# A decoder step: mLSTM's bias by selector and a mask behind the exponential, RWKV-7's state-free corrections in one go, and mixing blocks between mLSTM's thin products

## The chip, the cores and the metric

The kernel runs on one core of a Trainium2 chip. The metric is the device time of one execution in microseconds. TensorE does the matrix products ("products" below), VectorE and ScalarE the element-wise work, GpSimd (POOL) folds squares and issues DMAs, SyncE (SP) streams the weights.

## The reference

One inference step of a decoder trunk of two layers, in float32, for a prompt of 256 tokens and 8 samples of 4 tokens, 288 columns in all, with a model width of 1024. A layer is a token mixer, a cross-attention and a gated feed-forward part. The mixer projects the normed input, runs four branches of four heads (GLA, latent attention, RWKV-7, mLSTM) and mixes them under sigmoid gates:

```python
proj = h @ lp['w_in']
p_gla, p_mla, p_rwkv, p_mlstm, p_gate = _split_cols(proj, PROJ_SIZES)
...
branches = jnp.stack([o_gla, o_mla, o_rwkv, o_mlstm], axis=2)
up = jnp.einsum('btnc,ncd->btnd', branches, lp['w_branch'])
gates = jax.nn.sigmoid(p_gate.reshape(bsz, T, N_BRANCH, D_MODEL))
mixed = jnp.sum(gates * up, axis=2) @ lp['w_out']
```

mLSTM, in chunks, with `b` the sums of the log forget gates and `ib` the input gates:

```python
d = jnp.where(causal, b[..., :, None] - b[..., None, :] + ib[..., None, :], -jnp.inf)
m_t = jnp.maximum(b + m[..., None], jnp.max(d, axis=-1))
w_intra = jnp.exp(d - m_t[..., None]) * jnp.einsum('bhlk,bhsk->bhls', qb, kb)
```

RWKV-7 updates a state for each token by a delta rule: `S = S * w_t - (S kk_t) (kk_t a_t)^T + v_t k_t^T`, and reads `y_t = S r_t`, after a token shift of its projection. Each head's output is normed.

## The kernel before, in words

Everything is transposed: features on the 128 partitions, the 288 tokens in columns. Weights come as blocks of 128x128 through a ring of five slots of 16 blocks (`weight_ring`), in the order in which TensorE uses them. A product of one block with 288 columns is two instructions on TensorE in the profile. Each engine runs its own instruction stream, in the order written; semaphores join them. `wait` and `pe.wait_ge(*at(name))` wait for a stage, `step(..., name)` signals one. PSUM has eight banks: 0 to 5 for the branches, 6 and 7 for blocks that TensorE inserts between them.

Behind the projection the four branches follow each other on TensorE. Their chains of small products and element-wise steps would leave it waiting, so products that depend on nothing there are inserted: `fill(n)` the rest of the projection, `mix(until)` the mixing. Mixing is a list (`MIXING`) of 32 gate tiles of 8 products and 32 up tiles of 2, 320 products a layer; `mix(20)` continues the list up to product 20. A gate tile is a projection to a bank (6, but for the first), evicted by ScalarE through a sigmoid (`gate_out`; `later=True` copies it raw while another table is loaded, and `gates_made` applies the sigmoid then). An up tile is `w_branch` times a branch's output in bank 7; VectorE multiplies it by its gate and adds it to the sum (`up_out`). A tile waits until the one before it in its bank is read (`bank_free`). What is left of the list runs as one stream behind the branches (`mix(len(mixture))`), with the square and norm of the memory tokens between.

The part around the change, in TensorE's order: mLSTM's selectors (products over 4 partitions that spread rows of gate values) and turned keys; for each of four heads the bias of the exponential in a bank, as identity times a mask of 0 and -1e30 plus a selector product; q times k for two heads in banks 0 and 3, twice; numerators and denominators (`ml_num`) and the samples' state products, with left sides of 64 columns; a head norm (`ml_mean`, `ml_ss`); then RWKV-7: two low-rank products (`rw_lora`), norm of the keys (`rw_kks`), gate (`rw_gated`), bonus (`rw_bonus`), the pair matrices of 64x64 (`rw_pairs`), their inverses by ten levels (`rw_x`, `rw_y`), corrections (`rw_bg`), a loop over four chunks with the state (`rw_u`, `rw_ds`), the samples, and a head norm. `fence` makes TensorE wait for its own last product before it writes the same bank from another row of the array. VectorE's order has, between mLSTM's steps, the token shift of RWKV (`r_d`, `shifted(0..7)`) and the up tiles in turn.

The exponential reads the bias bank on ScalarE, three instructions a head; `weights(h)` on VectorE multiplies the result by q*k. GpSimd loads the memory tokens (`load_mem`) once RWKV's stores have landed and its output is made (`rw_done`); ScalarE squares them behind gate 20 (`MEM_SQUARES_AT`).

## Time and profile before

| what | value |
| --- | --- |
| median of 3 runs | 1768.76 us (1765.12 to 1772.4) |
| profiled execution | 1769.04 us, span of its records 1767.4 us |
| TensorE busy, products | 1695.5 us, 96% of the span, 10992 |
| VectorE busy | 577.4 us, 33% |
| ScalarE busy | 406.9 us, 23% |
| mean granted TensorE clock | 0.985 |

Busy products overlap and their ends are modelled, so 96% isn't the array at its peak. The granted clock is in parts of full speed. The rest of the execution, 1.6 us, lies around the span.

### The profile page before, as it was taken

Reading aid. Unit: us, or ns where it says so; the run is one execution under the profiler, and the core shown is the slowest. Engines: PE = TensorE matmul, PEld = TensorE weight load, DVE = VectorE, ACT = ScalarE, POOL = GpSimd, SP = SyncE. Lnnn points to the kernel's source line nnn. Section 1 sums busy time; section 2 is a strip of 40 time slices with the busy share of each in tenths; the row PEclk is TensorE's granted clock in tenths of the full one; section 3 lists DMA queues with packets and bytes.
Section 4 is the critical chain, followed back from the end, with each engine's and each line's share of the span. In section 5 each row is a group of like instructions: output and inputs, shape, how many; then the busy total and the mean of one; then the engine's idle time right before and its main releaser. Section 6 shows DMA issues by size and latency. Waiting matters only on the chain.

```text
span 1767.4 us, 27369 instructions
## 1 busy us (share of the span) xinstructions
PE 1695.5 (96%) x10992; PEld 1267.5 (72%) x10992; DVE 577.4 (33%) x1326; ACT 406.9 (23%) x909; POOL 125.5 (7%) x214
## 2 busy tenths in 40 slices
PE   7998999999999899999999989999999999999997
PEld 5676676678767677777766766766786676777775
DVE  1341565322033163330034316644120332533201
ACT  3231242131133231110132212422211333211101
POOL 1013000010010010000010040000000110000000
PEclk9999999999999999999999998999999999999999
DMA  9537241283447333433174272422733562343331
GB/s 356 175 118 263 108 120 51 75 324 142 144 183 293 123 105 139 143 133 125 61 257 170 82 274 97 122 72 70 314 133 143 212 264 99 120 143 139 128 119 50
DMA packets 63744, 273.54 MB, mean 155 GB/s; under 512 B 8449, under 2 KB 31426, under 8 KB 36354
## 3 DMA queue, kind: packets, MB, share of 16 engines
q1 hardware_dynamic: 50546, 208.57, 33.2%
q0 software_dynamic: 12512, 61.94, 9.3%
q8 instruction: 86, 1.41, 0.3%
q10 hardware_dynamic: 560, 1.30, 0.2%
q14 instruction: 40, 0.33, 0.1%
HBM read 262.58 MB, written 9.19 MB: 154 GB/s over the span
## 4 chain that ended last, share of the span: by engine, by line
PE 84%; DVE 4%; SPq 3%; issue 3%; DMA 2%; ACT 2%; ACTq 0%; POOL 0%; DVEq 0%; POOLq 0%
PE banks L820 42%; PE banks L849 16%; PE banks L771 5%; PE banks L827 5%; PE banks L878 5%; PE banks L804 4%; PE banks L768 2%; DVE work L1979 2%; SPq L611 2%; SPq L604 2%; PE banks L776 1%; PE banks L1507 1%; PE banks L1526 1%; DMA weight_ring<-in_w 1%; DVE squares L1988 1%
## 5 line engine op out<-in xcount | busy, mean ns | idle before, releaser
L820 PE MATMUL banks<-h_normed,weight_ring 128*128 128x288 f32 x1888 | 459.4, 406 | 1.1 <-ACT h_normed L1591 1.1
L820 PEld LDWEIGHTS banks<-h_normed,weight_ring 128*128 128x128 f32 x1888 | 358.6, 190 | 100.5 <-ACT h_normed L1591 1.5
L849 PE MATMUL banks<-h_normed,weight_ring 128*128 128x288 f32 x1024 | 280.3, 419 | 6.0 <-ACT values_by_token L1757 4.6
L849 PEld LDWEIGHTS banks<-h_normed,weight_ring 128*128 128x128 f32 x1024 | 191.4, 193 | 63.2 <-ACT values_by_token L1757 7.0
L820 PE MATMUL banks<-work,weight_ring 128*128 128x288 f32 (+1 forms) x960 | 226.8, 399 | 1.8 <-issue 1.8
L820 PEld LDWEIGHTS banks<-work,weight_ring 128*128 128x128 f32 x960 | 182.2, 190 | 46.1 <-issue 2.6
L1979 DVE TENSOR_TENSOR squares<-squares 128x288 f32<-128x288 f32 (+2 forms) x40 | 20.3, 509 | 329.3 <-ACT squares L1629 329.1
L804 PE MATMUL banks<-h_normed,weight_ring 128*128 128x288 f32 x448 | 116.6, 411 | 0.0
L1591 ACT ACTIVATE work<-banks 128x32 f32<-128x32 f32 (+8 forms) x152 | 59.7, 393 | 222.5 <-PE banks L771 54.7
L878 PE MATMUL banks<-h_normed,weight_ring 128*128 128x288 f32 x288 | 81.4, 444 | 19.7 <-DMA weight_ring<-in_w 13.7
L804 PEld LDWEIGHTS banks<-h_normed,weight_ring 128*128 128x128 f32 x448 | 82.4, 190 | 24.4 <-issue 4.3
L878 PEld LDWEIGHTS banks<-h_normed,weight_ring 128*128 128x128 f32 x288 | 60.1, 211 | 40.0 <-issue 16.8
L1629 ACT ACTIVATE squares<-banks 128x288 f32<-128x288 f32 x48 | 19.7, 411 | 264.3 <-PE banks L820 264.3
L1979 DVE TENSOR_TENSOR work<-work,banks 128x256 f32<-128x256 f32 (+4 forms) x156 | 57.2, 367 | 70.8 <-PE banks L820 52.5
L849 PE MATMUL banks<-o_branches,weight_ring 128*128 128x288 f32 x256 | 75.8, 424 | 0.5 <-DVE rwkv_projected L1979 0.4
L1958 ACT ACTIVATE work<-banks 128x256 f32<-128x256 f32 x40 | 15.4, 385 | 246.8 <-PE banks L820 246.7
L680 POOL TENSOR_TENSOR squares<-squares 128x288 f32<-128x288 f32 x42 | 35.1, 835 | 478.4 <-ACT squares L1619 478.3
L1985 DVE TENSOR_SCALAR work<-work,vectors 128x304 f32<-128x304 f32 (+1 forms) x48 | 20.8, 432 | 134.0 <-ACT work L1591 133.2
L771 PEld LDWEIGHTS banks<-work 64*64 64x64 f32 (+5 forms) x1712 | 42.3, 134 | 28.4 <-issue 17.0
L820 PE MATMUL banks<-rwkv_projected,weight_ring 128*128 128x288 f32 x256 | 62.4, 406 | 0.0
L771 PE MATMUL banks<-work 64*64 64x64 f32 (+6 forms) x1712 | 54.1, 230 | 8.1 <-DVE work L1979 5.4
L849 PEld LDWEIGHTS banks<-o_branches,weight_ring 128*128 128x128 f32 x256 | 48.7, 196 | 16.1 <-DVE rwkv_projected L1979 3.3
(307 smaller groups left out, 1647.6 us busy)
## 6 DMA issues: line engine op xcount, KB each, us to landing
weight_ring<-in_w SPq DMA_DIRECT2D x171, 1024.0 KB, 4.8
work<-in_pool SPq DMA_DIRECT2D x112, 144.0 KB, 4.5
work<-in_mem_k POOLq DMA_DIRECT2D x12, 1024.0 KB, 12.0
work<-in_mem_v POOLq DMA_DIRECT2D x12, 1024.0 KB, 9.5
work<-in_pool POOLq DMA_DIRECT2D x64, 144.0 KB, 3.8
weight_ring<-in_pool SPq DMA_DIRECT2D x48, 144.0 KB, 3.0
projected<-in_mem_k POOLq DMA_DIRECT2D x4, 1024.0 KB, 24.8
projected<-in_mem_v POOLq DMA_DIRECT2D x4, 1024.0 KB, 6.4
```

Source lines behind the costliest of these rows:

```text
L604: return [(p, eng.value_load(pages[0:1, b * PAGES + p:b * PAGES + p + 1], min_val=0, max_val=POOL - 1)) for p in range(PAGES) if p % 4 in ...
L611: eng.dma_start(kv[b][p % 4][:, p // 4, :], src).then_inc(S(f"{full}{b}"), 16)
L680: ins = nc.gpsimd.tensor_tensor(SQ[:, 0, :], SQ[:, 0, :], SQ[:, k, :], ALU.add)
L768: return mm(out, lhs, rhs, start=False, stop=True, skip_group_check=True)
L771: return mm(out, lhs, rhs, start=True, stop=True, skip_group_check=True)
L804: last = mm(ps[:, BANK[g], 0:N], block_of(t[2] + k), H[:, k, :], start=k == 0, stop=k == KD - 1)
L820: last = mm(ps[:, bank, 0:width], block_of(first + k), rhs(k), start=k == 0, stop=k == n - 1)
L827: last = mm(ps[0:a.shape[1], bank, :], a, four, start=k == 0, stop=k == n // 4 - 1)
L849: last = mm(ps[:, BANK[g], 0:N], block_of(t[2] + k), H[:, k, :] if t[0] == "gate" else O[:, 2 * n + k, :], start=k == 0, stop=k == t[3] - 1)
L878: return mm(ps[:, BANK[g], 0:N], block_of(t[2] + k), H[:, k, :], start=k == 0, stop=k == KD - 1)
L1591: step(A(out, in_, ACT.Copy), signal)
L1979: step(v.tensor_tensor(out, a, b, op), signal)
```

## The change

Four things. (1) The bias is a selector product alone, of 288 columns, and no longer holds the mask; ScalarE takes the exponential of it, and VectorE takes the minimum of that with a matrix of ones and zeros, before it multiplies by q*k. Heads 2 and 3 have their q*k in banks 4 and 5 instead of 0 and 3, and wait for the exponentials there instead of the weights. The waits for turned keys are finer (`ml_k01`, `ml_k2`). (2) `mix` is called at more places between mLSTM's products, with smaller steps, and its limits from there on are 8 to 12 higher; three gate tiles instead of one follow the first up tile, and ScalarE's and VectorE's order follows. Six of the eight token shifts and two up tiles move on VectorE. (3) RWKV-7's products that need no state, `r_tt` times `r_bv`, are done for all four chunks ahead of the loop, into two halves of bank 0; `rw_bg` writes the two halves of a tile to two banks and has no fence. (4) The sample tokens of RWKV-7 get a bank each, and their wait moves behind the mixing.

```diff
-    MIXING += [("up", *_dn)] + [("gate", *_m) for _m in (MIX[_k + 2:_k + 3] if _k < 4 else MIX[_k + 2:_k + 5] if _k == 4
-                                                       else MIX[_k + 4:_k + 5])]
+    MIXING += [("up", *_dn)] + [("gate", *_m) for _m in (MIX[2:5] if _k == 0 else MIX[_k + 4:_k + 5])]
...
-MADE_LATER = (0, 1, 4, 6, 7)
+MADE_LATER = (0, 1, 2, 5, 7)
...
-        RW_BG = ((4, 5), (2, 3), (0, 1))
-        RW_TOKENS = ((4, 5), (0, 1), (0, 0))
+        RW_BG = ((4, (5, 0)), (2, (3, 1)), (0, (1,)))
+        RW_TOKENS = ((4, 5), (0, 1), (0, 1))
...
+                        mix(18 + 2 * hp)
...
-                    mix(20)
-                    pe.wait_ge(*at("ml_k"))
+                    mix(22)
...
                     for hp in range(2):
+                        for h in (2 * hp, 2 * hp + 1):
+                            pe.wait_ge(*at(("ml_k01", "ml_k2", "ml_em", "ml_em")[h]))
+                            sel = C("sel_h", 4 * P, 4)[:, h * P:(h + 1) * P]
+                            put(ps[:, (4, 5, 1, 2)[h], 0:N], sel, l_nm[0:4, 0:N]).then_inc(S("ml_b"), 1)
+                        mix(24 + 2 * hp)
                         if hp:
-                            pe.wait_ge(*at("ml_em"))
-                        for h in (2 * hp, 2 * hp + 1):
-                            bias = ps[:, (4, 5, 1, 2)[h], :]
-                            sel = C("sel_h", 4 * P, 4)[:, h * P:(h + 1) * P]
-
-                            put(bias[:, 0:128], ident, C("bias_m", 416)[:, 0:128])
-                            add(bias[:, 256:416], ident, C("bias_m", 416)[:, 256:416])
-                            add(bias[:, 0:256], sel, l_nm[0:4, 0:TP])
-                            add(bias[:, 256:416], sel, l_nm[0:4, P:N]).then_inc(S("ml_b"), 1)
-                        if hp:
-                            mix(24)
-                            pe.wait_ge(*at("ml_w", 2))
-                        pair = [(ps[:, 3 * odd, :], PR[64 * odd:64 * odd + 64, MK + hp, :], PR[64 * odd:64 * odd + 64, MQ + hp, :])
-                                for odd in range(2)]
+                            pe.wait_ge(*at("ml_e", 2))
+                        else:
+                            pe.wait_ge(*at("ml_k"))
+                        pair = [(ps[:, ((0, 3), (4, 5))[hp][odd], :], PR[64 * odd:64 * odd + 64, MK + hp, :],
+                                 PR[64 * odd:64 * odd + 64, MQ + hp, :]) for odd in range(2)]
...
-                        mix(22 + 4 * hp)
+                    mix(32)
...
+                    mix(34)
                     for b in range(NB):
+                        if b == 4:
+                            mix(36)
...
-
-                    pe.wait_ge(*at("ml_em"))
+                    mix(37)
+
+                    pe.wait_ge(*at("ml_vb"))
...
-                    mix(28)
+                    mix(40)
...
+                    mix(42)
...
-                    mix(36)
+                    mix(48)
...
-                    mix(46)
+                    mix(52)
...
-                    mix(56)
+                    mix(64)
...
-                    mix(66)
+                    mix(74)
...
-                    mix(74)
+                    mix(84)
...
-                    mix(82)
+                    mix(92)
...
-                            if i == 2 and two:
-                                pe.wait_ge(*at("rw_tokc", 5))
...
                     def rw_x_samples():
                         pe.wait_ge(*at("rw_off", 11))
+                        pe.wait_ge(*at("rw_tokc", 6))
...
-                        for s in chunks_of(i):
-
-                            if s.start:
-                                fence(last)
-                            for h, r, hp in halves:
+                        for h, r, hp in halves:
+                            for bank, s in zip(gt, chunks_of(i)):
                                 c = hp * n + s.start
-                                last = put(ps[r, gt, c:c + m], r_tok[i][s, 0, h * 64:(h + 1) * 64], r_tt[i][s, h, 0:m])
+                                put(ps[r, bank, c:c + m], r_tok[i][s, 0, h * 64:(h + 1) * 64], r_tt[i][s, h, 0:m])
...
-                    mix(92)
+                    mix(98)
                     rw_pairs(1)
-                    mix(102)
+                    mix(108)
...
                         rw_x(level)
-                        mix(104 + 2 * level)
+                        mix(110 + 5 * level // 2)
                         if level in RW_LAST:
                             rw_y_last(level)
                         else:
                             rw_y(level)
                             rw_y(level + 1)
-                        mix(106 + 2 * level)
+                        mix(min(113 + 5 * level // 2, 132))
...
-                    mix(124)
+                    mix(136)
+                    for i in range(2):
+                        pe.wait_ge(*at("rw_bgc", i + 1))
+                        for h in range(4):
+                            for s in chunks_of(i):
+                                mm(ps[s, 0, i * 256 + h * 64:i * 256 + (h + 1) * 64], r_tt[i][s, h, :], r_bv[i][s, h * 64:(h + 1) * 64],
+                                   start=i == 0 and h == 0, stop=True, skip_group_check=True).then_inc(S("rw_u0"), 1)
...
-                        pe.wait_ge(*at("rw_bgc", i + 1))
                         if c:
                             pe.wait_ge(*at("rw_st", c))
-
-                        for h, r, hp in halves:
-                            hc = slice(h * 64, (h + 1) * 64)
-                            last = mm(ps[s, 0, hc], r_tt[i][s, h, :], r_bv[i][s, hc], start=h == 0, stop=c == 0,
-                                      skip_group_check=True)
                         for odd in ((c % 2, 1 - c % 2) if c else ()):
                             if odd != c % 2:
                                 fence(last)
+                            else:
+                                pe.wait_ge(*at("rw_u0", 16))
                             for h, r, hp in halves[odd::2]:
-                                last = add(ps[s, 0, h * 64:(h + 1) * 64], r_gt[i][r, hp, s], r_st[r, hp, :])
-                        last.then_inc(S("rw_u"), 1)
-                        mix(126 + 4 * c)
+                                last = add(ps[s, 0, i * 256 + h * 64:i * 256 + (h + 1) * 64], r_gt[i][r, hp, s], r_st[r, hp, :])
+                        if c:
+                            last.then_inc(S("rw_u"), 1)
+                        mix(138 + 4 * c)
...
-                        mix(128 + 4 * c)
+                        mix(140 + 4 * c)
...
-                        for a, b, i, n in ((0, 256, 0, P), (256, 384, 1, P), (384, 416, 2, NS)):
-                            step(A(l_w[0:n, h, a:b], ps[0:n, (4, 5, 1, 2)[h], a:b], ACT.Exp, bias=l_gw[0:n, i * 8 + h:i * 8 + h + 1]),
-                                 "ml_e" if i == 2 else None)
+                        for a, b, q, i, n in ((0, 256, 0, 0, P), (256, 384, P, 1, P), (384, 416, TP, 2, NS)):
+                            step(A(l_w[0:n, h, a:b], ps[0:n, (4, 5, 1, 2)[h], q:q + b - a], ACT.Exp,
+                                   bias=l_gw[0:n, i * 8 + h:i * 8 + h + 1]), "ml_e" if i == 2 else None)
+                    raw_gates.append(gate_out(later=True))
...
-                    gate_out()
...
-                    raw_gates.append(gate_out(later=True))
                     tables(SIGMOID)
                     gates_made(*raw_gates)
+                    gate_out()
...
+                        gt, second = gt[0], gt[-1]
...
-                            copy(r_gt[i][:, :, 0:n], ps[:, gt, 0:2 * n].rearrange("p (a b) -> p a b", a=2), "rw_bgc")
+                            for s, bank in zip((slice(0, CH), slice(CH, P)), (gt, second)):
+                                copy(r_gt[i][:, :, s], ps[:, bank, 0:2 * n].rearrange("p (a b) -> p a b", a=2)[:, :, s],
+                                     "rw_bgc" if s.start else None)
...
-                    gate_out()
...
-                        if level == 5:
+                        if level in (1, 5):
...
-                        wait("rw_u", c + 1)
-                        copy(r_u[s, :], ps[s, 0, 0:256], "rw_uc")
+                        if c:
+                            wait("rw_u", c)
+                        else:
+                            wait("rw_u0", 16)
+                        copy(r_u[s, :], ps[s, 0, c // 2 * 256:c // 2 * 256 + 256], "rw_uc")
...
                     rw_level(10)
+                    gate_out()
                     rw_bv_gt(2)
+                    wait("rw_u", 4)
+                    copy(r_x[2][:, 0:2, 0:NS], ps[:, 4:6, N:N + NS], "rw_uc")
                     gate_out()
-                    wait("rw_u", 5)
-                    copy(r_x[2][:, 0:2, 0:NS], ps[:, 4:6, N:N + NS], "rw_uc")
                     wait("rw_ut")
                     copy(r_u[0:NS, :], ps[0:NS, 1, 0:256], "rw_utok")
-                    gate_out()
...
+                               .broadcast_to([n, nh, 64]), MUL, {1: "ml_k01", 2: "ml_k2"}.get(i) if h0 or i == 1 else None)
...
+                        qk = ps[:, (0, 3, 4, 5)[h], :]
+                        tt(l_w[:, h, 0:384], l_w[:, h, 0:384], C("mask_m", 416)[:, 0:384], MIN)
+                        tt(l_w[0:NS, h, 384:416], l_w[0:NS, h, 384:416], C("mask_m", 416)[0:NS, 384:416], MIN)
...
-                    tt(r_d, RE[:, :, 0:EXT - 1], RE[:, :, 1:EXT], SUB)
                     weights(0)
                     weights(1)
-                    for hp in range(2):
-                        spread(l_vb, 64 * hp, VT[0:NS, 2, 256 + hp * P:256 + (hp + 1) * P])
                     wait("load_ml", 32)
                     tt(l_nq.rearrange("p a (b t) -> p a b t", b=NB), l_qw.rearrange("p a (b t) -> p a b t", b=NB),
                        l_n0.rearrange("p a (b o) -> p a b o", o=1).broadcast_to([P, 2, NB, TS]), MUL)
                     weights(2)
                     weights(3)
-                    for j in range(8):
-                        shifted(j)
+                    for hp in range(2):
+                        spread(l_vb, 64 * hp, VT[0:NS, 2, 256 + hp * P:256 + (hp + 1) * P], "ml_vb" if hp else None)
+                    tt(r_d, RE[:, :, 0:EXT - 1], RE[:, :, 1:EXT], SUB)
+                    shifted(0)
...
+                    shifted(1)
                     up_out()
...
+                    for j in range(2, 8):
+                        shifted(j)
+                    up_out()
...
-                    up_out()
...
+                    up_out()
...
+    m[:, 0:128] = m[:, 256:384] = row <= col
+    m[:, 128:256] = 1.0
+    m[:NS, 384:416] = same4 & (r4 <= c4)
+    put("mask_m", m)
```

## Rows read from the trace of the kernel before

**Rows 1.** Windows, six stretches of layer 0: us, busy of engines, clock, DMA
```profile
193.70:211.95 18.25, 16.85 (x101) 12.51 (x101) 11.28 (x22) 7.36 (x17) 0.00 (x0) 1.00 0.41 171
211.95:230.07 18.12, 17.74 (x204) 13.52 (x205) 14.12 (x26) 1.98 (x4) 0.00 (x0) 0.72 0.01 2
230.07:261.70 31.63, 29.23 (x122) 21.53 (x120) 22.61 (x40) 17.89 (x27) 3.22 (x6) 1.00 0.47 136
261.70:298.64 36.94, 34.61 (x705) 25.94 (x705) 24.06 (x54) 9.56 (x23) 0.00 (x0) 1.00 0.25 88
298.64:322.21 23.57, 23.07 (x308) 16.95 (x309) 3.96 (x12) 3.65 (x10) 0.00 (x0) 1.00 0.14 47
322.21:353.44 31.23, 28.20 (x256) 19.63 (x255) 14.39 (x25) 7.20 (x20) 1.33 (x3) 1.00 0.20 71
```

**Rows 2.** Windows: the first two stretches of layer 1
```profile
1069.35:1089.45 20.10, 19.90 (x100) 14.58 (x100) 11.28 (x22) 7.36 (x17) 0.00 (x0) 0.83 0.37 157
1089.45:1107.44 17.99, 17.89 (x205) 13.46 (x206) 14.12 (x26) 1.98 (x4) 0.00 (x0) 0.72 0.01 2
```

**Rows 3.** Windows: two microseconds of layer 0's second stretch
```profile
222.00:224.00 2.00, 2.00 (x39) 1.96 (x35) 2.00 (x1) 0.00 (x0) 0.00 (x0) 0.50 0.04 8
```

**Rows 4.** TensorE's waits, both layers: us in total, times, longest us
```profile
PE banks L771 <- DVE work L1979: 5.4, 12, 0.6
...
PE banks L849 <- ACT values_by_token L1757: 4.6, 6, 1.0
...
PE banks L771 <- ACT work L1778: 2.5, 2, 1.3
...
PE banks L771 <- DVE work L1991: 1.5, 3, 0.8
...
PE banks L776 <- ACT work L1591: 1.5, 2, 0.7
...
PE banks L771 <- DVE work L1988: 0.8, 2, 0.6
```

**Rows 5.** The chain that ended last, one piece: start, us, what
```profile
354.67 46.56 PE banks L849 x192
```

**Rows 6.** Timeline of TensorE, layer 0: start, us, what, idle before
```profile
199.51 0.49 PE L771 MATMUL banks<-constants 128*128 128x128 f32 x2 [0.76 <-DVE work L1991]
...
202.69 1.10 PE L771 MATMUL banks<-projected 64*128 64x256 f32 x12
...
223.91 6.32 PE L849 MATMUL banks<-h_normed,weight_ring 128*128 128x288 f32 x16
...
276.72 1.24 PE L849 MATMUL banks<-o_branches,weight_ring 128*128 128x288 f32 x4
...
277.89 1.16 PE L771 MATMUL banks<-work 64*64 64x64 f32 x64
...
298.64 2.50 PE L771 MATMUL banks<-work 64*64 64x64 f32 x64 [0.34 <-DVE work L1979]
...
302.23 0.67 PE L1395 MATMUL banks<-work 64*64 64x64 f32 x8
```

**Rows 7.** Timeline of VectorE, layer 0
```profile
211.93 6.43 DVE L1988 SCALAR_TENSOR_TENSOR squares<-work,vectors,rwkv_projected 128x256 f32<-128x256 f32 x16
...
246.82 0.46 DVE L1979 TENSOR_TENSOR rwkv_projected<-banks,values_by_token 128x288 f32<-128x288 f32 x1 [0.20 <-PE banks L849]
...
254.25 1.07 DVE L1988 SCALAR_TENSOR_TENSOR work<-squares,vectors,work 128x288 f32<-128x288 f32 x2
```

**Rows 8.** VectorE's groups by form, 193 to 262 us: busy, mean ns
```profile
L1979 DVE TENSOR_TENSOR work<-work 128x576 f32<-128x576 f32 x8 | 6.1, 758 | 1.0 <-ACT work L1802 0.8
...
L1988 DVE SCALAR_TENSOR_TENSOR work<-banks,work 128x384 f32<-128x384 f32 x4 | 2.2, 558 | 3.1 <-PE banks L771 3.1
```

**Rows 9.** Timeline of GpSimd, layer 0
```profile
361.13 0.54 POOL L596 DMA_DIRECT2D work<-in_mem  x1 [6.88 <-DMA out_shift_ps<-work]
```

**Rows 10.** DMA issues: KB each, median us to landing
```profile
work<-in_mem POOLq DMA_DIRECT2D x2, 1024.0 KB, 6.1
```

More of the change, by code:

```diff
@@ L1447, in _ @@
                     last.then_inc(S("rw_ut"), 1)
-                    mix(168)
+                    mix(178)
                     pe.wait_ge(*at("rw_utc"))
@@ L1460, in _ @@
                     last.then_inc(S("rw_ds"), 1)
-                    mix(172)
+                    mix(182)
                     pe.wait_ge(*at("rw_yc"))
@@ L1876, in _ @@
                     tables(SIGMOID)
-                    for k in range(18, len(MIX)):
+                    for k in range(19, len(MIX)):
                         gate_out()
@@ L2450, in _ @@
                     tt(O[:, 4:6, :], r_t, r_g, MUL, "rw_done")
-                    for k in range(15, len(MIX)):
+                    for k in range(16, len(MIX)):
                         up_out()
```

55 lines of the change are left out of this document (26 added, 29 removed).

## The prediction

> **What bounds the kernel now.** I read the stretches first [rows 1, 2]. TensorE is busy in nearly all of each one between the first gates of mLSTM (193.70 us) and the last head norm of RWKV-7 (353.44 us): 16.85 of 18.25 us, 17.74 of 18.12, and so on, while VectorE has 14.12 of 18.12 at most. So a microsecond of TensorE's work taken out, or of its waits, is a microsecond of time, as long as the other engines' chains keep up. Second, the granted clock in the same rows: 1.00 nearly everywhere, but 0.72 in the stretch with mLSTM's numerators in both layers, and 0.83 in layer 1's stretch before it. It isn't idleness: a slice in the middle is 2.00 of 2.00 us busy at a clock of 0.50 [rows 3]. Third, the waits: small ones, none over 1.3 us here [rows 4]. Fourth, what a mixing block costs: in the pure stream at the end of a layer 192 instructions take 46.56 us [rows 5], so 0.2425 us each and 0.485 us for one product of two instructions; at the low clock 16 of them took 6.32 us against 3.88 (223.91 us, [rows 6]).
>
> I number six stretches by the rows of layer 0: 1 (from 193.70), 2 (211.95), 3 (230.07), 4 (261.70), 5 (298.64), 6 (322.21 to 353.44). They hold 10, 10, 46, 40, 18 and 36 products of mixing, counted from the limits given to `mix`; afterwards, by the same borders, 16, 16, 44, 40, 20 and 34. So 186 products instead of 176 are done at the last head norm and 10 fewer remain for the stream behind it: 4.85 us that only move. The sum leaves them out.
>
> **Stretch 1: bias by selector.** Two heads' bias, eight products, takes from 199.51 to 202.69 us [rows 6], 3.18 us; four heads about 6.3. What remains is one product of 288 columns a head; at 0.485 us that is 1.94. **-4.3 us a layer.** VectorE gets eight new minima: 128x384 at 0.56 us by the nearest row [rows 8], and 32x32 at about 0.2, so 3.0 us in all. They lie in the time of the exponentials and of q*k, since they start once an exponential is there, and VectorE's long difference and its two spreads, which stood before and between the weights, move behind them. If that cover were gone, the 3.0 us would stand on the path; I expect the fourth weight ready about 1 us before TensorE asks. The waits stay: 0.76 and 0.6 now in layer 0 [rows 4, 6], afterwards some 0.7 for the first turned keys (two products of mixing now cover them instead of four), 0.2 for the next, and 0.5 where a mixing block needs bank 6, which ScalarE empties only behind twelve exponentials. Nothing in layer 0; layer 1 has hardly any of these waits, being slowed by its clock (see there).
>
> **Pieces.** mLSTM gets 14 insertions of mixing where it had 8. One of four instructions takes 1.17 us (276.72 to 277.89, [rows 6]) and not 0.97, since the thin product behind it starts late. Behind long pieces I see about half of that, so I take 0.15 for six more: **+0.9 a layer**; bounds 0 and 1.2.
>
> **Clock.** Stretch 2 is 18.12 us at 0.72, so 5.1 us of full speed were not granted; 2.4 of them are seen in the one piece above. I take 4.8 in each layer. Stretch 1 of layer 1 is 20.10 us at 0.83 against 18.25 at 1.00 in layer 0 for the same work, say 2. Before each fall TensorE did thin products for several microseconds without mixing. Where thin products alternate with a microsecond of mixing, as in stretch 4 (1.17 and 1.16 us in turn, [rows 6]), the clock is 1.00 [rows 1]. After the change stretches 1 and 2 are about 45% mixing, in pieces of 0.5 to 3 us. So I take the clock as given back: **-11.6 us in both layers**; the other bound is nothing. The Trainium skill ("TensorE: Matmul & The Clock Gate", Part 1) has idle time as what throttles the array, with 1.2 and 2.4 GHz as its two states; here the 0.50 is the lower one, but it came with the engine busy, so the trace and that account differ. By that account, filling a stretch without idle time gives nothing back and the gain is 11.6 us smaller.
>
> **Stretch 2** otherwise: the wait of 0.4 for a bank in front of the first up-block goes, **-0.4 a layer** (an estimate from the bank's earlier release). The reciprocal stays, under more mixing.
>
> **Stretch 3: order on VectorE.** Six of the eight token shifts (6.43 us for all, so 4.8, [rows 7]) move behind the mean, ahead of the state update (four instructions of about 0.7 by the 0.76 of 576 elements, [rows 8], and four small ones: 3.8). RWKV's first products wait for that state. From the centred h on, VectorE needs 4.8 + 0.5 + 3.8 = 9.1 us, TensorE about 1 us until the square is there and 14 products, 7.9 in all: a wait of 1.2. Later, the up-block that VectorE takes behind `rw_clamped` is now the last of the ten products issued there; before, it had been done by about then. From it to `rw_bp` VectorE needs 8.5 us (246.82 to 255.32, [rows 7]); TensorE has one stage and ten products over it, 5.9: a wait of about 2.8. Next VectorE has one up-block and seven instructions of 0.76, 6.0 us, against TensorE's 5.0: a wait of 0.9. With 0.5 elsewhere that is 5.4, against 2.4 now (1.3, 0.6 and 0.6 a layer, [rows 4]): **+3.0 a layer**; bounds 0 and 4.
>
> **Stretch 4.** Six waits for VectorE a layer make 2.7 us, none over 0.6 [rows 4]; four of them, about 0.45 each, stand ahead of a level, and get a third product in front of them: **-1.8 a layer**; bound nothing, if VectorE's adds and masks then set the pace of a level.
>
> **Stretch 5.** Without its fences, the 32 products of `rw_bg` should take what 32 take in a level: 1.16 instead of 2.50 us, **-1.3**. The state-free corrections take 0.67 us in each of four chunks [rows 6]; all at once some 0.7, while the three later chunks keep a part as the start-up of their state products: **-1.0**. Each of the 16 products now signals its end; the Trainium skill (the same page, "The cost: per-tile semaphore tail") gives 26 ns for each such signal, by which they would take 0.4 more and the sum be 0.8 larger; no row of this kernel shows a product train that signals at each step. ScalarE's two copies more lie under the four products inserted there. Bounds for both: nothing, if the waits for ScalarE's copies take their place.
>
> **Stretch 6.** The wait of 0.75 for the last tokens goes (they get another bank); of the three for a gate's eviction, 2.3 us a layer, the one of 0.6 is counted in stretch 3, one of 0.8 goes by ScalarE's new order, and one of 1.0 becomes one for VectorE's spread [rows 4]: **-1.5 a layer**; bound nothing.
>
> **Behind it.** The memory tokens are requested at 361.13 us [rows 9] and land 6.1 us later [rows 10], 13.8 after the last head norm. ScalarE waits for them behind gate 20, now only 16 products, 7.8 us, behind that norm instead of 26. It is held until they are there, and bank 6 with it: by two gates later TensorE has caught up with about 1.5 us of it in layer 0, where a store delayed the request, and 0.3 in layer 1. **+1.8** in all; bounds 0 and 5.
>
> **Sum**, both layers: bias -8.6, pieces +1.8, clock -11.6, bank -0.8, stretch 3 +6.0, stretch 4 -3.6, stretch 5 -4.6, stretch 6 -3.0, memory tokens +1.8: -22.6; and +1.2 for the waits that layer 1's stretch 1 gets back at full clock: -21.4. The profiled execution took 1769.04 us, within 0.02% of the median. Predicted 1747.6.
>
> **Rivals.** *All as above:* 1747.6, own range 1742 to 1753, chance 0.50. *The clock still falls:* the identity products that filled the array are gone, and products over four partitions remain; layer 1 fell behind just those. Against it speaks stretch 4. Then 11.6 less is gained and 1.2 not lost: 1758. Chance 0.25. *RWKV's part does nothing:* the waits of stretches 4 to 6 are set by VectorE and ScalarE and only change their names; 11.2 is lost: 1758.8. For it: nearly all of them name those engines. Chance 0.10. *The waits of stretch 3 don't grow* and the memory tokens come in time: 7.8 more, 1739.8. Chance 0.10. *Slower:* the clock falls all through mLSTM, in stretches 1 and 2 of both layers. Half the clock doubles 15.5 us of mixing and perhaps 8 of thin work a layer: up to +46 in all, near 1794. It decides from 30 us on, two thirds of that. For it: layer 1 already falls in both stretches. Against: layer 0 holds 1.00 through stretch 1 with less mixing. Chance 0.05.
>
> **Range and chances.** A difference of 0.5%, 8.8 us, is about the least that a measurement of this kernel tells from no change. 1738 to 1760 leaves out the slow case and a third of the two at 1758. Faster by over 0.5%, under 1760: 0.50 + 0.10 + two thirds of 0.35, 0.83; within it 0.12; slower 0.05.
>
> **What would show it.** Right: a granted clock of 1.00 in stretches 1 and 2 of both layers; a wait of about 2.8 us for VectorE at the bonus product and of 1.2 at RWKV's first products; no wait of 0.4 in the levels; 1.2 us for `rw_bg`. Wrong: 0.50 of the clock in those stretches; ScalarE or VectorE named in waits of over 2 us among mLSTM's weights; or waits of TensorE for the weight ring, since blocks are wanted earlier.

## The result, and the profile after

The changed kernel takes 1758.19 us (median of 15 runs, 1755.23 to 1765.46) against 1768.78 before (15 runs): a ratio of 0.9945, 95% interval 0.9934 to 0.9957. That is 10.6 us less, half of the 21.4 that were forecast. The time lies in the range and a hair from the rival "the clock still falls" (1758). The profiled execution took 1762.54 us and is one of the slower ones. Helper lines moved by one to six, so L771, L849, L1979, L1988 and L1991 are now L772, L850, L1985, L1994 and L1997.

The windows of the six stretches of layer 0, and the first three of layer 1; the number behind POOL's is the granted clock:

```profile
194.33:211.68 17.35, 16.53 (x88) 11.20 (x89) 9.89 (x27) 8.64 (x20) 0.00 (x0) 1.00 0.43 180
211.68:231.90 20.22, 20.22 (x218) 14.04 (x218) 14.04 (x17) 2.37 (x4) 0.00 (x0) 0.83 0.16 54
231.90:266.20 34.30, 29.74 (x117) 21.95 (x115) 27.47 (x53) 16.22 (x25) 3.22 (x6) 0.95 0.36 125
266.20:302.63 36.43, 34.51 (x706) 25.91 (x705) 24.50 (x55) 9.96 (x24) 0.00 (x0) 1.00 0.17 60
302.63:326.42 23.79, 22.47 (x313) 16.35 (x313) 3.96 (x12) 4.00 (x12) 0.00 (x0) 1.00 0.25 90
326.42:357.04 30.62, 28.54 (x252) 19.96 (x251) 14.38 (x25) 7.20 (x20) 1.33 (x3) 0.94 0.18 62
...
1068.37:1085.72 17.35, 16.52 (x88) 11.20 (x89) 9.89 (x27) 8.63 (x20) 0.00 (x0) 1.00 0.43 181
1085.72:1105.96 20.24, 20.24 (x218) 14.04 (x218) 14.05 (x17) 2.37 (x4) 0.00 (x0) 0.83 0.15 53
1105.96:1140.62 34.66, 29.75 (x117) 21.92 (x116) 27.48 (x53) 16.22 (x25) 3.22 (x6) 0.95 0.36 124
```

Against [rows 1]: stretch 1 is 0.90 us shorter and holds six products of mixing more (2.91 us), so it gained 3.81. Stretch 2 got six more too and grew by 2.10, a gain of 0.81, at a clock of 0.83 where 0.72 stood and 1.00 was forecast. Stretch 3 lost 3.64 by the same count, and its clock, 1.00 before, is 0.95. Stretches 4 and 5 gained 0.51 and 0.75; stretch 6 lost 0.36, with its clock down to 0.94. In layer 1 the first stretch is at 1.00 instead of 0.83 [rows 2].

TensorE's waits, both layers: us in total, times, longest:

```profile
PE banks L772 <- DVE work L1994: 6.0, 2, 3.2
PE banks L772 <- DVE work L1985: 5.0, 10, 0.7
PE banks L850 <- ACT values_by_token L1757: 4.3, 5, 1.6
...
PE banks L772 <- DVE work L1997: 3.6, 4, 1.5
PE banks L769 <- DVE projected L1985: 2.3, 2, 1.1
```

The first is the forecast stall at the bonus product. The second is 5.4 in [rows 4]: the waits of the levels have hardly gone, and their longest grew. TensorE's timeline in layer 0 shows where:

```profile
259.47 1.24 PE L772 MATMUL banks<-work,constants 128*128 128x288 f32 x4 [2.83 <-DVE work L1994]
260.54 5.73 PE L850 MATMUL banks<-h_normed,weight_ring 128*128 128x288 f32 x16
...
288.52 0.69 PE L772 MATMUL banks<-work 64*64 64x64 f32 x32 [0.70 <-DVE work L1985]
...
302.63 1.63 PE L772 MATMUL banks<-work 64*64 64x64 f32 x64 [0.34 <-DVE work L1985]
...
306.32 1.15 PE L1386 MATMUL banks<-work 64*64 64x64 f32 x32
...
317.61 1.24 PE L850 MATMUL banks<-h_normed,weight_ring 128*128 128x288 f32 x4 [0.97 <-ACT values_by_token L1757]
```

Sixteen instructions of mixing behind the stall take 5.73 us, against 4.04 for the same sixteen at full clock: for the first part of them the clock is at half. The background products take 1.63 where 1.2 were forecast and 2.50 stood [rows 6]; the corrections at once take 1.15 where 0.7 were forecast; and a gate's eviction is late by 0.97 in the chunks, which was not forecast.

**How clock and work are told apart.** The runs of one kernel differ by up to 15 us, and each run's mean granted clock goes with it: five of the six runs of e1, below, have 0.993, 0.992, 0.991, 0.989 and 0.985 and took 1750.6, 1752.2, 1755.4, 1757.3 and 1764.2 us; the sixth, 0.987 and 1764.6, lies off that order. Over all kernels of this study, a least-squares line through each run's deviations from its own kernel's means gives 1.24 us for a thousandth of the clock (standard error 0.06). So each kernel has a mean clock, and a mean time carried along that line to a clock of 0.988 (with the standard error of each). Each ratio is against the runs of the kernel before made beside it. The first row's median is that of the 15 runs beside the change; its clock and its last column are from the 66 runs beside the variants, on four chips, whose mean clocks agree (0.9860 to 0.9866):

```
                                    median  ratio [95%]             clock (runs)        at 0.988
before                             1768.78                          0.9863 (66) .0003   1766.6 0.2
the change                         1758.19  0.9945 [0.9934 0.9957]  0.9888 (15) .0004   1760.4 0.5
e1  up-block later                 1756.32  0.9922 [0.9900 0.9944]  0.9895 (6)  .0013   1759.2 1.0
e2  memory tokens earlier          1758.28  0.9941 [0.9919 0.9964]  0.9883 (7)  .0010   1759.4 0.8
e3  mixing in lumps                1761.91  0.9956 [0.9941 0.9971]  0.9853 (9)  .0002   1758.7 0.4
e4  bias alone                     1769.93  0.9999 [0.9985 1.0013]  0.9816 (12) .0008   1761.1 0.3
e5  mixing closer in stretch 2     1761.99  0.9956 [0.9943 0.9969]  0.9886 (5)  .0005   1762.7 0.7
e6  levels and one gate            1752.72  0.9905 [0.9890 0.9921]  0.9905 (6)  .0004   1756.2 1.0
e8  four corrections               1750.67  0.9898 [0.9876 0.9919]  0.9908 (6)  .0007   1754.9 0.8
e9  no narrow sample products      1755.81  0.9911 [0.9888 0.9934]  0.9895 (6)  .0008   1756.4 0.6
e10 RWKV's state-free part back    1758.81  0.9946 [0.9927 0.9964]  0.9908 (6)  .0007   1763.2 0.6
e12 bias alone, and identity       1769.83  1.0006 [0.9994 1.0019]  0.9860 (12) .0006   1767.8 0.4
e14 the change, and identity       1763.74  0.9977 [0.9965 0.9990]  0.9901 (12) .0006   1766.7 0.4
```

By the means, the change takes 9.4 us off: 0.0025 of clock, 3.1 us, and 6.2 at equal clock. Forecast were 11.6 and 9.8. The split depends on the slope. The lines of single kernels lie between 1.0 and 2.0 (e5's five runs apart); with the changed kernel's own 1.74 it would be 4.4 and 5.0. Either way both parts stay well under what was forecast.

### The profile page after: what moved, and what is told of

It reads as the page before. It is cut to its first block, busy times and chain, and to the rows that moved or that the text cites. A ratio compares the mean times of both kernels' runs of the same rounds, so it can differ in the third digit from the quotient of the medians.

```text
span 1760.9 us, 27295 instructions
## 1 busy us (share of the span) xinstructions
PE 1686.6 (96%) x10944; PEld 1255.3 (71%) x10944; DVE 583.2 (33%) x1342; ACT 407.4 (23%) x913; POOL 125.6 (7%) x214
## 4 chain that ended last, share of the span: by engine, by line
PE 84%; DVE 6%; DMA 3%; issue 3%; SPq 2%; ACT 2%; POOL 0%; ACTq 0%; DVEq 0%; POOLq 0%
PE banks L821 42%; PE banks L850 15%; PE banks L772 5%; PE banks L805 5%; PE banks L828 5%; PE banks L879 3%; PE banks L769 3%; DVE work L1985 2%; SPq L612 1%; PE banks L777 1%; PE banks L1507 1%; DMA weight_ring<-in_pool 1%; DVE o_branches L1985 1%; PE banks L1526 1%; SPq L605 1%
## 5 line engine op out<-in xcount | busy, mean ns | idle before, releaser
L850 PE MATMUL banks<-h_normed,weight_ring 128*128 128x288 f32 x1024 | 287.9, 424 | 5.0 <-ACT values_by_token L1757 4.3
L850 PEld LDWEIGHTS banks<-h_normed,weight_ring 128*128 128x128 f32 x1024 | 192.5, 195 | 65.9 <-issue 9.1
L1985 DVE TENSOR_TENSOR squares<-squares 128x288 f32<-128x288 f32 (+2 forms) x40 | 20.3, 509 | 329.3 <-ACT squares L1629 329.2
L1591 ACT ACTIVATE work<-banks 64x256 f32<-64x256 f32 (+10 forms) x156 | 60.4, 387 | 217.0 <-PE banks L821 54.2
L1985 DVE TENSOR_TENSOR work<-work,banks 128x256 f32<-128x256 f32 (+4 forms) x156 | 57.2, 367 | 70.1 <-PE banks L821 52.4
L850 PE MATMUL banks<-o_branches,weight_ring 128*128 128x288 f32 x256 | 74.5, 415 | 0.0
L1991 DVE TENSOR_SCALAR work<-work,vectors 128x304 f32<-128x304 f32 (+1 forms) x48 | 20.7, 432 | 134.1 <-ACT work L1591 133.6
L772 PEld LDWEIGHTS banks<-work 64*64 64x64 f32 (+5 forms) x1712 | 41.6, 134 | 26.7 <-issue 16.8
L772 PE MATMUL banks<-work 64*64 64x64 f32 (+6 forms) x1712 | 53.4, 232 | 5.9 <-DVE work L1985 3.5
L821 PEld LDWEIGHTS banks<-rwkv_projected,weight_ring 128*128 128x128 f32 x256 | 48.6, 190 | 14.2 <-issue 1.0
```

The lines of the kernel that those rows point to most:

```text
L772: return mm(out, lhs, rhs, start=True, stop=True, skip_group_check=True)
L821: last = mm(ps[:, bank, 0:width], block_of(first + k), rhs(k), start=k == 0, stop=k == n - 1)
L850: last = mm(ps[:, BANK[g], 0:N], block_of(t[2] + k), H[:, k, :] if t[0] == "gate" else O[:, 2 * n + k, :], start=k == 0, stop=k == t[3] - 1)
L1591: step(A(out, in_, ACT.Copy), signal)
L1985: step(v.tensor_tensor(out, a, b, op), signal)
L1991: step(v.tensor_scalar(out, a, s1, s2, op0, op1), signal)
```

## The experiments

**e4, the selector bias alone,** on the kernel before.

```
-  put(bias[:, 0:128], ident, C("bias_m", 416)[:, 0:128])
-  add(bias[:, 256:416], ident, C("bias_m", 416)[:, 256:416])
-  add(bias[:, 0:256], sel, l_nm[0:4, 0:TP])
-  add(bias[:, 256:416], sel, l_nm[0:4, P:N]).then_inc(S("ml_b"), 1)
+  put(bias[:, 0:N], sel, l_nm[0:4, 0:N]).then_inc(S("ml_b"), 1)
...
+  tt(l_w[:, h, 0:384], l_w[:, h, 0:384], C("mask_m", 416)[:, 0:384], MIN)
```

> The kernel before with the selector bias and VectorE's masks alone: mixing, banks and orders stay as they were. The prediction has 4.3 us a layer for the products. Theory A (that work is the gain, VectorE's minima are covered): stretch 1 shorter by 4 us in both layers, 8 us in all, with the mean clock at 0.986. Theory B (the minima stand on the path here, where the spreads and the difference still stand between the weights): a wait of 1 to 2 us for the last weight in each layer, 4 to 6 in all. Theory C (without the identity products over 128 partitions the clock falls more): the mean clock at 0.984 or less, 3 us lost by that.

Nothing is gained: 0.9999. At equal clock it is 5.5 us faster, and the clock is 0.0047 lower, 5.8 us. Windows of stretches 1 and 2 of layer 0, and TensorE's timeline in the first:

```profile
194.33:213.75 19.42, 17.73 (x76) 11.55 (x76) 14.22 (x30) 7.37 (x17) 0.00 (x0) 0.74 0.38 157
213.75:231.57 17.82, 17.82 (x204) 13.47 (x205) 14.13 (x26) 1.98 (x4) 0.00 (x0) 0.71 0.01 2
...
201.00:202.00 1.00, 1.00 (x8) 0.66 (x8) 1.00 (x1) 0.93 (x3) 0.00 (x0) 0.93 0.51 213
202.00:203.00 1.00, 1.00 (x11) 0.71 (x8) 1.00 (x1) 0.94 (x3) 0.00 (x0) 0.50 0.08 33
```
```profile
200.14 1.23 PE L771 MATMUL banks<-projected,constants 4*128 4x288 f32 x4 [0.76 <-DVE work L1988]
201.30 1.39 PE L771 MATMUL banks<-projected 64*128 64x256 f32 x12
202.62 2.29 PE L849 MATMUL banks<-h_normed,weight_ring 128*128 128x288 f32 x4
204.84 2.29 PE L771 MATMUL banks<-projected,constants 4*128 4x288 f32 x4
...
213.75 0.66 PE L771 MATMUL banks<-work,values_by_token 128*64 128x128 f32 x8 [0.94 <-DVE work L1985]
```

With 25 instructions less the stretch is longer than before, at 0.74 instead of 1.00. The clock is 0.93 in the microsecond from 201 and 0.50 from 202, behind the first selectors and among q*k, with TensorE busy all through from 200.14 us on (the wait of 0.76 ahead of that stands in the kernel before too, where the clock stays at 1.00 [rows 1, 6]), and blocks and selectors of four instructions that take 1.24 in the changed kernel take 2.29. The wait of 0.94 for the last weight is theory B's, and it is small (0.64 before). Theory C decides, by the mean over 12 runs; the profiled execution, at 0.979, is one of those with the lowest clock.

**e12, an identity product put back,** on e4: it computes nothing that is used.

```
+  put(bias[:, 0:N], ident, C("mask_m", 416)[:, 0:N])
   put(bias[:, 0:N], sel, l_nm[0:4, 0:N]).then_inc(S("ml_b"), 1)
```

> The kernel before with the selector bias alone, as run earlier (mean clock 0.9816 in 12 runs, against 0.9862 before the change in 32), and one product more in each head: the identity with the mask, 128x288, ahead of the selector, which overwrites it. It adds 0.485 us a head, 3.9 in all, of work that the result doesn't need. Theory A (the products over 128 partitions, which the selector bias removes, held the clock): the mean clock comes back to 0.985 or more, worth some 4.5 to 5 us, and the time is that of the selector bias alone or 1 us less, 1768 to 1769.5. Theory B (the clock fell for the shorter time between the blocks, or for something else): the clock stays at 0.981 to 0.983 and the kernel is 3 to 4 us slower, near 1773.

The mean clock comes back to 0.9860, and 6.7 us of added work cost 1.2 in the means. Theory A, by the mean over 12 runs. Where in a layer the clock is won, no trace shows: the profiled execution, at 0.982 the lowest of the 12, falls in stretch 1 of layer 0 again (0.72 from 195.31 to 219.50 us). The price at equal clock is above the 3.9 us expected, and the rows say why: where an identity product and a selector alternate, they start 0.68 us apart, not 0.485.

```profile
201.12 0.75 PE L771 MATMUL banks<-constants 128*128 128x288 f32 x2 [0.75 <-DVE work L1989]
201.80 0.75 PE L771 MATMUL banks<-projected,constants 4*128 4x288 f32 x2
202.48 0.75 PE L771 MATMUL banks<-constants 128*128 128x288 f32 x2
```

Two heads so take 2.7 us at full clock, where e4's two selectors take 1.16: 6.2 in all.

**e3, mLSTM's mixing in lumps,** on the changed kernel.

```
-                        mix(18 + 2 * hp)
...
-                        mix(24 + 2 * hp)
                         if hp:
+                            mix(26)
                             pe.wait_ge(*at("ml_e", 2))
...
-                    mix(34)
...
-                        if b == 4:
-                            mix(36)
...
-                    mix(37)
...
-                    mix(42)
```

> The changed kernel with mLSTM's mixing in 8 insertions instead of 14, the same 32 products up to the end of the stretch: none among the selectors, one instead of two among the bias, none among the numerators. Over the runs so far a thousandth of the mean granted clock goes with 1.56 us of the time (pooled over six kernels), and the mean clock is 0.9860 before (12 runs) and 0.9888 after the change (15 runs). Theory A, the prediction's (mixing between thin products keeps the clock up): the clock falls back to about 0.986, and the kernel is 4 us slower for that, less some 2 for six insertions less in each layer: +2. Theory B (the change's gain in clock comes from elsewhere, from the eight bias products or by chance): the clock stays at 0.9885 to 0.989, and the kernel is 2 to 3 us faster than the changed one by the insertions.

Theory A. The clock falls to 0.9853, 4.3 us; the insertions saved give 1.7 at equal clock, 0.14 each for twelve, where the prediction took 0.15. So spreading is worth 2.6 us in the means. In e3's profile the fall in stretch 2 is as deep as before the change, 0.72:

```profile
211.00:229.00 18.00, 17.44 (x202) 12.19 (x202) 13.98 (x16) 0.47 (x2) 0.00 (x0) 0.72 0.18 61
```

The changed kernel, e1, e2, e6, e8 and e10 have the spread mLSTM in common. Their profiled executions fall in stretch 2 in 4 of 12 layers (six executions of two), and stay at 1.00 in the other 8. Here is e10 in the two microseconds of [rows 3]:

```profile
222.00:224.00 2.00, 2.00 (x22) 1.41 (x20) 1.93 (x3) 0.00 (x0) 0.00 (x0) 1.00 0.00 0
```

In the kernel before, e3, e4 and e12, whose mixing is in lumps, all 8 layers fall there. So spreading does keep the clock up in stretch 2, but not in every execution.

**e14, the identity product on the changed kernel.** The same added line.

> The changed kernel with the same extra identity product ahead of each head's selector (128x288, overwritten), eight in all. With the selector bias alone that product brought the mean clock from 0.9816 to 0.9860 and cost 6.7 us at equal clock. Theory A (the loss by the selector bias still weighs beside the spread blocks, so the two add): the mean clock rises from 0.9888 to 0.992 or more, and the time is 1760 to 1762, the product's work less 4 to 5 us of clock. Theory B (the blocks spread between the thin products have already made up for it): the clock stays at 0.988 to 0.990, and the kernel is 4 to 7 us slower, 1763 to 1766.

Theory B: 5.6 us slower in the median, and the clock only 0.0013 higher (standard error 0.0007). Where the blocks are spread, little of the loss by the selectors is left to be had.

**e5, mixing closer among the tiny products,** on the changed kernel.

```
-                        if b == 4:
-                            mix(36)
+                        if b in (2, 4, 6):
+                            mix(34 + b)
...
-                    mix(37)
+                    mix(42)
...
-                    mix(40)
+                    mix(44)
...
-                    mix(42)
+                    mix(44)
```

> The same 16 products of mixing in the stretch of the numerators, put closer: two behind every second sequence of the sample products (64x4, 32 instructions in 1.1 us), two behind the sums, two behind the sample states; 4 instead of 10 are left behind those. Theory (the clock falls behind the run of products of 1 to 32 columns, in which only 3 of 16 mixing products lie now): the fall to 0.50 at 219.2 us (layer 0) and 1093.3 (layer 1), 6.9 and 7.0 us long, goes or is halved: 1.7 to 3.4 us a layer less, of which some 0.3 is lost by one more insertion and a wait of up to 0.5 for the normalised numerator: 3 to 6 in all. Rival (what lies between the tiny products doesn't matter for the clock): the same low stretch in length, 0.3 to 1 a layer longer.

A miss. The profile has no fall in stretch 2 of either layer, but one behind it in both, and over five runs the mean clock is the same 0.9886; at equal clock it is 2.2 us slower.

**e9, most sample products with the state left out,** on the changed kernel.

```
-                        for den, h, r, hp, out in sums[:4]:
+                        for den, h, r, hp, out in ():
...
-                        for h, r, hp in halves:
+                        for h, r, hp in halves if b == NB - 1 else ():
```

> The changed kernel without most of the sample products: of mLSTM's 128 instructions a layer with 64x4 operands all but none are left out, of RWKV's 64 with 64x8 all but 8, so that the outputs of the samples lack the state's share. The work is 2.2 and 1.9 us a layer, some 8 in all. Theory A (the falls of the clock at 219 and 342 us come from these runs of narrow products): no fall in the two stretches of either layer, mean clock above 0.990, and the kernel 10 to 14 us faster than the changed one. Theory B (the falls belong to no particular product; they come somewhere in mLSTM and RWKV anyway): the mean clock stays at 0.9885 to 0.9895 with falls at other places, and the kernel is 6 to 8 us faster.

Nearer theory B: the clock is 0.9895, within its error of the changed kernel's, and other places show the falls. Only 4.0 us of the 8 come at equal clock. So the sample products alone are not to blame, and what e5 and e9 visibly move is the place of a fall.

**e1, VectorE's up-block behind the cumulative sums.**

```
   ts(r_t, ps[:, 4:6, 0:N], 1e-24, 2.0 ** 20, MAX, MUL, "rw_clamped")
-  up_out()
...
+  up_out()
   wait("rw_inv")
```

> VectorE takes the up-block that stood behind the clamp (it waits there 3.05 us for TensorE's last product of ten) behind the four cumulative-sum operations instead. Theory (the stall at the bonus product, 2.83 and 3.19 us, is this wait on VectorE, and the low clock of 3.4 us right behind it, in which 16 instructions took 5.73 instead of 4.04 us, is that stall's doing): the stall falls below 0.3 us, the clock stays at 1.00 behind it, a new wait of about 0.8 us appears at RWKV's pair products, and the kernel gets 3.7 us a layer shorter, 7 to 8 in all. Rival 1 (the clock falls whatever the stall does): no stall, the same low stretch, some 5 in all. Rival 2 (VectorE sets the pace, so the wait only moves to the pair products): the stall's time comes back there, 0 to 2 in all.

It gained 1.2 us at equal clock (error 1.1), not 5 to 8. VectorE's timeline in both layers, then TensorE's:

```profile
249.94 2.13 DVE L1985 TENSOR_TENSOR work<-work 128x576 f32<-128x576 f32 x5 [2.02 <-DMA out_ml_m_ps<-work]
...
1127.42 2.13 DVE L1985 TENSOR_TENSOR work<-work 128x576 f32<-128x576 f32 x5 [3.24 <-DMA out_ml_m_ps<-work]
```
```profile
256.91 1.24 PE L772 MATMUL banks<-work,constants 128*128 128x288 f32 x4 [1.79 <-DVE work L1994]
257.98 4.04 PE L850 MATMUL banks<-h_normed,weight_ring 128*128 128x288 f32 x16
262.95 1.39 PE L772 MATMUL banks<-work 64*64 64x64 f32 x80 [0.92 <-DVE work L1985]
...
1134.40 1.39 PE L772 MATMUL banks<-work,constants 128*128 128x288 f32 x4 [3.03 <-DVE work L1994]
1135.58 5.62 PE L850 MATMUL banks<-h_normed,weight_ring 128*128 128x288 f32 x16
```

Behind the wait for the block stood another, which no theory named: the cumulative sums overwrite mLSTM's state and wait for its store, requested once that state is done. In layer 1 the store takes all that the move gave. In layer 0 the stall shrinks to 1.79, the block behind it runs at full clock, and the 0.9 us wait that the prediction put at the pair products appears.

**e6, limits of the levels and one gate.**

```
-  mix(110 + 5 * level // 2)
+  mix(111 + 5 * level // 2 - (level == 0))
...
-  mix(min(113 + 5 * level // 2, 132))
+  mix(min(114 + 5 * level // 2, 132))
...
-                        if c == 2:
+                        if c == 1:
                             gate_out()
```

> Two orders corrected in RWKV. (1) The limits inside the levels are 110, 114, 116, 119, 121, ... instead of 110, 113, 115, 118, 120, ..., so that an up-block that VectorE takes in a level is finished in one insertion. (2) ScalarE takes a gate behind the second chunk's correction instead of the third's. Theory (the two waits of 0.70 us for VectorE in front of a level and the one of 0.97 us for a gate's eviction in the chunks come from these): they go, 1.4 and 1.0 us a layer, 4 to 5 in all. Rival (VectorE's adds and masks, and ScalarE's copies, set the pace there, as bound in the prediction): the waits move to the next level and to the next copy, 0 to 1 in all.

The theory: 4.2 us at equal clock (error 1.1). In layer 0 the two waits of 0.70 and the one of 0.97 are gone, and 0.82 stands in front of the background products where 0.34 did. Its waits of TensorE:

```profile
PE banks L772 <- DVE work L1985: 3.2, 6, 0.8
PE banks L850 <- ACT values_by_token L1757: 2.8, 3, 2.0
```

**e10, RWKV's state-free products as before,** on the changed kernel.

```
+  for s in chunks_of(i):
+      if s.start:
+          fence(last)
...
-  for i in range(2):
-      pe.wait_ge(*at("rw_bgc", i + 1))
...
+  last = mm(ps[s, 0, hc], r_tt[i][s, h, :], r_bv[i][s, hc], start=h == 0, stop=c == 0,
...
```

> The changed kernel with RWKV's state-free products as they were before the change: the 32 products of the background with a fence between chunks in one bank, and each chunk's correction inside the chunk. Limits and orders stay. The prediction has 2.3 us a layer for these two (1.3 and 1.0), 4.6 in all; in the profile of the changed kernel the 32 products take 1.63 instead of 2.50 us, the 16 corrections at once 1.15. Theory A (0.9 from the background, and the corrections are worth what they take out of the four chunks, 4 times 0.67 less 1.15 less what the later chunks pay as start-up): the kernel is 3 to 4.6 us slower than the changed one at the same clock, near 1763 us. Theory B (the chunks wait for ScalarE's and VectorE's copies either way, so the corrections come for nothing inside them): 1 to 2 us slower, near 1760.5.

Window of its stretch 5, with the same products of mixing as the changed kernel's 23.79:

```profile
300.06:325.65 25.59, 24.11 (x313) 17.72 (x313) 3.96 (x12) 3.65 (x10) 0.00 (x0) 1.00 0.23 84
```

So the part is worth 1.80 us a layer, 3.6 in all, and 2.8 at equal clock (error 0.8): between the theories, nearer A. The plain median shows none of it, since these six runs had a mean clock of 0.9908. Why they had it is open; e6 and e8 have that clock with the state-free part in place.

**e2, the memory tokens requested earlier.**

```
-  pool.wait_ge(*at("stores_rw", 48))
   dma(pool, "load_mem", c_mem[:, :, :], t_in["mem"])
+  pool.wait_ge(*at("stores_rw", 48))
```

> GpSimd requests the memory tokens as soon as RWKV's output is done, not after the three stores of the state. Theory (the 1.63 us wait of TensorE in layer 0's stream for a gate's eviction, behind ScalarE's wait for these tokens, comes from the late request): the request is issued some 6.8 us earlier in layer 0, the 1.63 us goes, layer 1 hardly changes: 1.6 us in all. Rival (the earlier transfer shares the DMA engines with the weights and the ring is late instead): the wait goes and as much is lost in waits for the ring, 0.

No gain can be told (1.0 at equal clock, error 0.9). TensorE's wait in layer 0 stayed:

```profile
369.73 5.84 PE L850 MATMUL banks<-h_normed,weight_ring 128*128 128x288 f32 x16 [2.01 <-ACT values_by_token L1757]
```

The request came only 1.5 us earlier, not 6.8: 6.12 us behind the last head norm (359.02 less 352.90) where it had been 7.61 (364.65 less 357.04), because GpSimd now waits for RWKV's output.

```profile
359.02 0.54 POOL L597 DMA_DIRECT2D work<-in_mem  x1 [5.31 <-DVE o_branches L1985]
```

The transfer, beside the stores now, took 8.2 us to land; it took 6.1 before [rows 10]. So the tokens came 14.4 us behind the norm (367.29 less 352.90), no sooner than the 14.0 of the changed kernel.

**e8, the corrections together:** those of e1 and e6, and

```
+  wait("rw_inv")
+  tt(r_kk, r_kk, r_t, MUL)
+  tt(r_ka, r_kk, r_a, MUL)
   wait("stores_ml", 80)
...
-MEM_SQUARES_AT, MEM_SUMS_AT, MEM_SCALED_AT = 20, 23, 27
+MEM_SQUARES_AT, MEM_SUMS_AT, MEM_SCALED_AT = 21, 24, 27
```

> Four corrections together. The levels' limits and the early gate of the last run, which stood at -3.7 us at equal clock; the up-block behind the cumulative sums; RWKV's first two products of the normalised key on VectorE moved ahead of its wait for the store of mLSTM's state (2.02 and 3.24 us of idle time showed up there when the up-block no longer covered them); and the memory tokens' squares one gate later. Theory (each of these waits was on the path by itself): the wait at the bonus product from 2.83 and 3.19 to under 0.5 and 1.7, the one of 1.6 to 2.0 behind the memory tokens gone in layer 0: 1748 to 1751 us at a mean clock of 0.989 to 0.990. Rival (the store's landing or VectorE's total work sets the pace of the stretch, so that only the first two corrections count): 1752 to 1754.

1750.67 us, 0.9898 of the kernel before. The time is in the theory's range, but at a clock of 0.9908; at the 0.9895 that the theory took it would be about 1753, the rival's. At equal clock it is 5.5 us faster than the changed kernel, and 1.3 faster than e6 (error 1.3), so no more than e6's part is shown. In its profile the stall at the bonus product is 1.48 in layer 0 and none in layer 1.

## Why the prediction was off

**The step that failed is the clock term, -11.6.** It took the fall to half clock as the doing of thin products without mixing among them, and so as given back by spreading the blocks. The runs show effects of opposite sign inside the change. The selector bias, counted as pure gain, takes the clock from 0.9863 to 0.9816, which eats its 5.5 us entirely (e4), and one identity product a head brings it back (e12). Spreading raises it by 0.0035 (e3) and, in its place, leaves little to the identity products (e14). These two come to -0.0012, and the change as a whole to +0.0025, 3.1 us. The 0.0037 between them came with the rest of the change: e3, with the bias by selector and its mixing in lumps, has 0.9853 where e4 has 0.9816. e3 has 16 instead of 10 products of mixing in stretch 1, and other banks, orders and RWKV products; which of these does it, no run separates. The prediction named the loss by the selectors as its rival with 0.25, from layer 1 falling behind the selectors [rows 2], and put stretch 4 against it, where thin products alternate with mixing at 1.00. That argument held for the spread blocks in part (stretch 2 stays at 1.00 in 8 of 12 layers, e3), but did not ask what the bias products had been doing for the clock. It also sized the term from one execution, while the clocks of before's runs differ by up to 0.012. The Trainium skill ("TensorE: Matmul & The Clock Gate", Part 1) names idle time as what throttles. e4's fall began 1.7 us into a busy stretch, behind a wait that did no harm before, so that rule alone would not have shown it.

**The other terms came to -6.2 instead of -9.8.** Right in size, or nearly: the products of the bias (3.81 in stretch 1 of layer 0 with its insertions, 4.3 less 0.45 forecast), the price of an insertion (0.14 for 0.15), the stall at the bonus product (2.83 and 3.19 for 2.8), the wait for mLSTM's state (1.46 for 1.2) and the memory tokens (they came 14.0 us after the last head norm, 371.05 less 357.04, for 13.8, and the wait behind them was 1.63 in layer 0 for 1.5), and stretch 6 (31.22 to 28.94 us in layer 1, at full clock, with two products less: 1.3 for 1.5). On the kernel before, though, the bias alone gave 5.5 at equal clock (e4) for the 8.6 of both layers; about 1 of the gap is the wait for the last weight, 0.94 and 0.95 where 0.64 and 0.20 stood, and the rest is open. Two terms were too large. The levels gave 0.51 instead of 1.8 a layer, since the new limits cut two up-blocks in two and VectorE took them late (e6). Stretch 5 gave 0.75 instead of 2.3: 0.97 of that is the gate that ScalarE takes one chunk late, and the rest is size, 1.63 and 1.15 us where 1.2 and 0.7 stood in the sum. The 0.45 more for the corrections is near the 0.4 that the prediction gave, outside its sum, for their 16 signals; no run separates the signals from the rest. That is 2.8 a layer too much; stretch 3 cost about 1 less than forecast in layer 0 (3.64, of which 1.7 is its fall, for 3.0), since the block at half clock hid the wait of 0.9 at the pair products. Correcting the limits and the gate alone gave 4.2 us (e6, error 1.1), about the 3.6 that was missing.

**The stall's second price** was not forecast. In the changed kernel and its variants, 17 stalls of 2.8 to 3.4 us at the bonus product were traced, and half clock came right with or behind 15 of them. The products there then take 1.5 to 1.8 us longer (5.73 instead of 4.04 in the changed kernel's layer 0), of which 0.9 comes back as the wait at the pair products goes. Of three cases at 1.8 or less one has it (e8, layer 0); before the change, with no wait at the bonus product, the stretch was at 1.00 [rows 1]. Here the rule of the Trainium skill ("TensorE: Matmul & The Clock Gate", Part 1), idle time, agrees with the rows. What the stalls do to the mean clock is not shown: e6 has them and 0.9905, e8 has one short one and 0.9908.

## What to carry over

A product taken out of TensorE is not worth its time until the clock of the stretch that it leaves has been looked at: do the part alone, in enough runs for a mean clock. Compare kernels by time and clock together, since chance falls of a few microseconds each are larger than most steps here. And when an operation is moved behind a wait, look for the next wait on that engine first: the store of a state can stand just behind the one you see.

## What was not expected of the hardware

The mean granted clock of one and the same program differs between its executions (0.979 to 0.991 before the change, 0.978 to 0.986 in e4), and carries its time with it. And a product whose result is overwritten can pay for nearly all of its work: in e12, 6.7 us at equal clock cost 1.2.
